# Moving one conditioning chunk from layer 0 to layer 1, and one copy of ScalarE to another place in its queue

**Profiler page.** The page is one execution under the profiler, slowest core; times in us unless marked ns, Lnnn a source line. Parts: engine busy times, 40 slices in busy tenths (PEclk is TensorE's granted clock), DMA queues, the critical chain, the costliest instruction groups (busy, mean ns, idle before and its releaser), DMA issues. The chain is left out here.

```text
span 1878.0 us, 24533 instructions
## 1 busy us (share of the span) xinstructions
PE 1778.8 (95%) x10834; PEld 1350.2 (72%) x10834; DVE 465.8 (25%) x1014; ACT 318.5 (17%) x722; POOL 0.2 (0%) x4
## 2 busy tenths in 40 slices
PE   5999999998998899999999999899999999899997
PEld 3675887886663566666766677688888876788886
DVE  4411225434024221111101245422100134411001
ACT  4110013112214111000000124321100134111000
POOL 0000000000000000000000000000000000000000
PEclk9999999999999999999999999899999999999999
DMA  9353666557799999999999952187644131354430
GB/s 380 156 224 127 237 234 239 196 201 304 286 417 375 381 421 411 420 421 422 421 420 421 414 188 90 51 332 280 234 157 156 69 113 64 121 207 149 155 112 23
DMA packets 61378, 470.84 MB, mean 251 GB/s; under 512 B 7543, under 2 KB 11032, under 8 KB 11864
## 3 DMA queue, kind: packets, MB, share of 16 engines
q1 hardware_dynamic: 60184, 467.98, 64.0%
q10 hardware_dynamic: 1088, 1.28, 0.2%
HBM read 468.19 MB, written 1.05 MB: 250 GB/s over the span
## 5 line engine op out<-in xcount | busy, mean ns | idle before, releaser
L2393 PE MATMUL bank<-hT,ring 128*128 128x256 f32 x1024 | 222.5, 379 | 0.0
L2416 PE MATMUL bank<-second_work,ring 128*128 128x256 f32 x1024 | 221.3, 379 | 0.0
L2416 PEld LDWEIGHTS bank<-second_work,ring 128*128 128x128 f32 x1024 | 194.6, 190 | 26.5
L2393 PEld LDWEIGHTS bank<-hT,ring 128*128 128x128 f32 x1024 | 194.3, 190 | 26.0
L1282 PE MATMUL bank<-hT,ring 128*128 128x256 f32 x672 | 152.9, 384 | 8.2 <-DMA ring<-in_w_ff 5.4
L1282 PEld LDWEIGHTS bank<-hT,ring 128*128 128x128 f32 x672 | 126.7, 191 | 40.9 <-DMA ring<-in_w_ff 12.4
L603 PE MATMUL bank<-hT,ring 128*128 128x256 f32 x704 | 153.5, 379 | 0.0
L603 PEld LDWEIGHTS bank<-hT,ring 128*128 128x128 f32 x704 | 133.5, 190 | 18.9 <-issue 1.2
L1713 PE MATMUL bank<-ring,rowsT 128*32 128x512 f32 x1024 | 120.0, 603 | 0.3
L1282 PE MATMUL bank<-tmp,ring 128*128 128x256 f32 x384 | 87.2, 382 | 7.6 <-DMA ring<-in_w_ff 6.6
L1282 PEld LDWEIGHTS bank<-tmp,ring 128*128 128x128 f32 x384 | 71.7, 190 | 27.3 <-DMA ring<-in_w_ff 13.7
(11 more groups left out here) (458 smaller groups left out, 1686.2 us busy)
## 6 DMA issues: line engine op xcount, KB each, us to landing
ring<-in_expert_w SPq DMA_DIRECT2D x192, 1024.0 KB, 12.6
ring<-in_w_ff SPq DMA_DIRECT2D x96, 1024.0 KB, 5.4
ring<-in_ada_w SPq DMA_DIRECT2D x36, 2048.0 KB, 8.5
ring<-in_w_in SPq DMA_DIRECT2D x27, 1024.0 KB, 8.3
ring<-in_w_in SPq DMA_DIRECT2D x13, 2048.0 KB, 10.9
ring<-in_w_out SPq DMA_DIRECT2D x12, 1024.0 KB, 5.9
ring<-in_ret_w_o SPq DMA_DIRECT2D x2, 2048.0 KB, 8.2
ring<-in_w_out SPq DMA_DIRECT2D x2, 2048.0 KB, 12.6
```

The costliest lines, as they stand in the source:

```text
L2393: mm = pe.matmul(ff_bank(n), w[:, k, (n % 2) * P:(n % 2 + 1) * P], hT[:, k, xs], start=k == 0, stop=k == DT - 1)
L2416: mm = pe.matmul(ff_bank(FT + i), w[:, f, :], W[:, 16 * h + f, :], start=h == f == 0, stop=h == 1 and f == FT // 2 - 1)
```

**Timings so far.**

| | us |
|---|---|
| median of 3 runs (1876.67 to 1880.2) | 1877.49 |
| the profiled execution | 1879.73 |
| its span in the trace | 1878.0 |
| TensorE (PE) busy, 95% of the span | 1778.8 |
| VectorE (DVE) busy, 25% | 465.8 |
| ScalarE (ACT) busy, 17% | 318.5 |

**Task.**

```python
def ada_params(cond, w, b):
    m = jax.nn.silu(cond) @ w + b
    return jnp.split(m, 6, axis=-1)

for l in range(DEPTH_2):
    sh1, sc1, g1, sh2, sc2, g2 = ada_params(c[:, None, :], ada_w[l], ada_b[l])
    h = modulate_2(rms_norm_2(x, norm1_g[l]), sh1, sc1)
    ...
    y_d = diff_post(o_d, diff_subln_g[l], lam_init)      # norm of the differential heads
    y = jnp.concatenate([y_a, y_b, y_c, y_d], axis=-1) @ w_out[l]
    x = x + g1 * y
    h2 = modulate_2(rms_norm_2(x, norm2_g[l]), sh2, sc2)
    x = x + g2 * sq_relu_mlp(h2, w_ff1[l], w_ff2[l])     # relu(h @ w1)**2 @ w2
return rms_norm_2(x, final_g)
```

**Patch.** Chunk 7 (columns 28 to 31, the second half of `sh2`) leaves the first feed-forward product of layer 0. Its weights come between the second and third chunk of layer 1's output projection, its products run after TensorE's partial products of the output projection in layer 1 (before the wait for `post`), and its transpose follows the products of chunk 10. VectorE copies it out and adds its bias between the reciprocal of the second norm and the eight scalings. ScalarE's copy of the last chunk in each of the two layers (chunk 3 in layer 0, chunk 11 in layer 1) moves from behind the eight shifts of the second norm to behind the second of them. The rest of the diff renumbers jobs and counts of semaphores.

```diff
--- before.py
+++ after.py
@@ -181,12 +181,12 @@
                 if section not in in_chunk[l]:
                     in_chunk[l][section] = len(chunks)
                     chunks.append(in2_views[l][section])
-            plan_both(f"out2_{l}", [wide("w_out_2", j, l, n=GW) for j in range(4)],
-                      [wide("ada_w_2", 1, 1)] if l == 0 else [], [0, 1 - l, 0, 0])
+            plan_both(f"out2_{l}", [wide("w_out_2", j, l, n=GW) for j in range(4)], [wide("ada_w_2", (1, 7)[l], 1)],
+                      [0, 1, 0, 0])
             if l == 0:
                 plan_both("ada2_rest", [wide("ada_w_2", j, 1) for j in range(2, 4)], [], [0] * 2)
                 plan_both(f"ff1_{l}", [wide("w_ff1_2", j, l, n=GW) for j in range(16)],
-                          [wide("ada_w_2", j, 1) for j in range(4, 10)], [0] + [0, 1] * 6 + [0] * 3)
+                          [wide("ada_w_2", j, 1) for j in (4, 5, 6, 8, 9)], [0] + [0, 1] * 5 + [0] * 5)
             else:
                 plan_both("ada2_last", [wide("ada_w_2", j, 1) for j in range(10, 12)], [], [0] * 2)
                 plan_both(f"ff1_{l}", [wide("w_ff1_2", j, l, n=GW) for j in range(16)], [], [0] * 16)
@@ -2166,11 +2166,13 @@
             spec = tmp[:, 4:6, :]
             sq = tmp[:, 4:8, :].rearrange("p a (b t) -> p (a b) t", t=T)
 
-            gating = Modulations([(c, mods[2][:, 4 * n + 4:4 * n + 8, :], 1)
-                                  for n, c in enumerate(at["out2_0_beside"] + at["ada2_rest"] + at["ff1_0_beside"])],
+            gating = Modulations([(c, mods[2][:, 4 * n:4 * n + 4, :], 1)
+                                  for n, c in zip((1, 2, 3, 4, 5, 6, 8, 9),
+                                                  at["out2_0_beside"] + at["ada2_rest"] + at["ff1_0_beside"])],
                                  [bank[5], bank[4]], bank[6:8], ada_part, ident)
-            gating_last = Modulations([(c, mods[2][:, 40 + 4 * n:44 + 4 * n, :], 1) for n, c in enumerate(at["ada2_last"])],
-                                      bank[4:6], bank[6:8], ada_part, ident, "last")
+            gating_last = Modulations([(c, mods[2][:, 4 * n:4 * n + 4, :], 1)
+                                       for n, c in zip((7, 10, 11), at["out2_1_beside"] + at["ada2_last"])],
+                                      [bank[5], bank[4]], bank[6:8], ada_part, ident, "last")
 
 
             TILES = [[(s, n, h) for s, n in order for h in range(2)] for order in IN_ORDER]
@@ -2199,7 +2201,7 @@
             def ada_after(l, n):
 
                 m = n - 5
-                return [3 + m // 4] if l == 0 and 0 <= m < 24 and m % 4 == 0 else []
+                return [3 + m // 4] if l == 0 and 0 <= m < 20 and m % 4 == 0 else []
 
             def store(sp):
 
@@ -2363,8 +2365,7 @@
                         pe.wait_ge(S("gated"), 2 * (l + 1))
                         for n in range(3):
                             some(n, (4, 5))
-                        if l == 0:
-                            gating.pe(pe, 0)
+                        (gating, gating_last)[l].pe(pe, 0)
                         for n in range(DT):
                             if n >= 3:
                                 if n % 2 == 0:
@@ -2440,7 +2441,7 @@
                             for n in range(1, 3):
                                 gating.pe(pe, n)
                         else:
-                            for n in range(2):
+                            for n in range(1, 3):
                                 gating_last.pe(pe, n)
                         feed_forward(l)
 
@@ -2512,12 +2513,14 @@
                         nc.scalar.activation(rstd[:, xs], bank[3][:, 0:T], ACT.Sqrt, bias=eps[:, 0:1], scale=1.0 / D)\
                             .then_inc(S("root"), 1)
 
-                    def shifted(mod, sh, count):
+                    def shifted(mod, sh, count, chunks=None):
 
                         for k in range(DT):
                             act.wait_ge(S("scaled"), count + k + 1)
                             nc.scalar.activation(hT[:, k, xs], hT[:, k, xs], ACT.Identity, bias=mod[:, sh + k, 0:1])\
                                 .then_inc(S("h"), 1)
+                            if k == 1 and chunks is not None:
+                                chunks.act(act, 2)
 
                     for l in range(LAYERS):
                         mod = mods[1 + l]
@@ -2544,8 +2547,7 @@
                         act.wait_ge(S("dsum"), l + 1)
                         nc.scalar.activation(dsq, bank[4][:, :].rearrange("p (j t) -> p j t", j=2), ACT.Sqrt,
                                              bias=eps[:, 0:1]).then_inc(S("droot"), 1)
-                        if l == 0:
-                            gating.act(act, 0)
+                        (gating, gating_last)[l].act(act, 0)
 
                         for n in range(DT):
                             act.wait_ge(S("out_out"), DT * l + n + 1)
@@ -2554,12 +2556,8 @@
                         if l == 0:
                             gating.act(act, 1)
                         else:
-                            gating_last.act(act, 0)
-                        shifted(mod, 24, 16 * l)
-                        if l == 0:
-                            gating.act(act, 2)
-                        else:
                             gating_last.act(act, 1)
+                        shifted(mod, 24, 16 * l, (gating, gating_last)[l])
 
                         for n in range(FT):
                             if l == 0 and n == 4:
@@ -2568,9 +2566,9 @@
                                         .then_inc(S("ctx_sq"), 1)
                             act.wait_ge(S("ff1_tile"), FT * l + n + 1)
                             if l == 1 and n == 30:
-                                act.wait_ge(S("last_turned"), 2)
+                                act.wait_ge(S("last_turned"), 3)
                             if l == 0 and n == 30:
-                                act.wait_ge(S("ada_turned"), 9)
+                                act.wait_ge(S("ada_turned"), 8)
                             nc.scalar.activation(W[:, n, :], ff_bank(n), ACT.Relu).then_inc(S("ff1_out"), 1)
                             for c in ada_after(l, n):
                                 gating.act(act, c)
@@ -2601,10 +2599,8 @@
                         all_of(dve, stt(out=gain[:, :, which:which + 1], in0=mod[:, sc:sc + 8, which:which + 1], scalar=1.0,
                                         in1=column(g), op0=ALU.add, op1=ALU.mult))
 
-                    def scaled(count):
-
-                        dve.wait_ge(S("root"), count)
-                        all_of(dve, nc.vector.reciprocal(rstd[:, xs], rstd[:, xs]))
+                    def scaled():
+
                         for k in range(DT):
                             stt(out=hT[:, k, xs], in0=xT[:, k, :], scalar=gain[:, k, 0:1], in1=rstd[:, xs], op0=ALU.mult,
                                 op1=ALU.mult).then_inc(S("scaled"), 1)
@@ -2734,14 +2730,19 @@
                             residual(l, ff_bank(n), 2, n).then_inc(S("out_out"), 1)
                             add_square(2 * l, n - 1)
                         gain_of(mods[1 + l], 32, col("norm2_g_2", 8 * l, 8))
-                        scaled(2 * l + 1)
+                        dve.wait_ge(S("root"), 2 * l + 1)
+                        all_of(dve, nc.vector.reciprocal(rstd[:, xs], rstd[:, xs]))
+                        if l == 1:
+                            gating_last.dve(dve, 1)
+                            dve.wait_ge(S("last_added"), 1)
+                            all_of(dve, add_ada_bias(mods[2], 28, 32, col("ada_b_2", 76, 4)))
+                        scaled()
                         if l == 0:
                             for n in range(1, 3):
                                 gating.dve(dve, n)
                         else:
-                            for n in range(2):
-                                gating_last.dve(dve, n)
-                            dve.wait_ge(S("last_added"), 2)
+                            gating_last.dve(dve, 2)
+                            dve.wait_ge(S("last_added"), 3)
                             all_of(dve, add_ada_bias(mods[2], 40, 48, col("ada_b_2", 88, 8)))
 
                         for n in range(FT):
@@ -2750,8 +2751,9 @@
                             for c in ada_after(l, n):
                                 gating.dve(dve, c)
                             if l == 0 and n == FT - 2:
-                                dve.wait_ge(S("ada_added"), 9)
-                                all_of(dve, add_ada_bias(mods[2], 16, 40, col("ada_b_2", 64, 24)))
+                                dve.wait_ge(S("ada_added"), 8)
+                                all_of(dve, add_ada_bias(mods[2], 16, 28, col("ada_b_2", 64, 12)),
+                                       add_ada_bias(mods[2], 32, 40, col("ada_b_2", 80, 8)))
                             if l == 0 and n == 6:
                                 dve.wait_ge(S("ctx_sq"), 2)
                                 for j, m in enumerate((4, 2, 1)):
```

(4 more changed lines are left out.)

**Outcome.** Change in run time: -0.35%.

The kernel after takes 1870.13 us (median of 8 runs, 1864.62 to 1872.2), the kernel before 1877.08 us in the same number of runs (1871.01 to 1882.12). The ratio is 0.9965 with a 95% interval of 0.995 to 0.998, so the change saves about 6.6 us (3.8 to 9.4 us). The profiled execution of after took 1868.66 us with a span of 1866.9 us, 11.1 us under the span of before. Its granted clock over the whole span was 0.986, as before.

What follows compares the result with a forecast made beforehand. TensorE was taken to bound this part of the kernel, busy in nearly all of the second block. Savings of 2.05 + 1.9 = about 4.0 us off 1877.5 us gave 1873.5 us, within 1871.3 to 1875.9 us.

Steps and rivals of the forecast that it cites:

- The chunk leaves layer 0: Layer 0's feed-forward: a chunk with its transpose holds back the next weight product; 2.05 us saved by taking it out.
- The chunk in layer 1's wait: Layer 1's wait for the heads' norm: the moved chunk takes 1.85 us, fits TensorE's idle 2.68 us, costs nothing.
- ScalarE's copy behind the second shift: Before layer 1's feed-forward: the last transpose starts near 1643.65 us instead of 1645.58 us; 1.9 us saved.
- The way to a slower end: Last 2 MB chunk, issued near 1623 us, lands near 1649: TensorE idles some 8 us, kernel 1881.5 us; slower 0.04.
- The chances: Whole kernel: faster by over 0.2% 0.52, within 0.2% 0.44, slower 0.04; the gain sits at the 3.75 us bound.

**Why the prediction fell short.**

The prediction was 1873.5 us, 4.0 us under before, with a range down to 1871.3 us. Measured were 1870.13 us, 6.6 us under before by the ratio of 0.9965 (3.8 to 9.4 us). The direction was right and the size too small; the median lies outside the range.

The main cause of the outcome is that three costs of TensorE, which is busy in 95% of the span, are gone in the trace of after: 2.15 us of a conditioning chunk in layer 0's feed-forward, 2.0 us of waiting for ScalarE's copy ahead of layer 1's feed-forward, and 1.69 us that half the clock cost behind an idle wait. They sum to 5.8 us. The first two were in the prediction; the third was not. From the forecast's own start, 1877.5 us, a saving of 5.8 us leads to 1871.7 us, inside the range. Of the 1.5 us from there to the measured 1870.13 us, 0.4 are that the kernel before itself measured 1877.08 us; no trace shows a cause for the other 1.1 us, which are smaller than the scatter of the runs.

**The chunk leaves layer 0: 2.05 us forecast, 2.15 us measured.** The mechanism was right. The size was read from one chunk and its transpose, and missed 0.10 us by which the weight products around it were slower (13.91 us for 64 between two chunks, 13.81 us for 64 uninterrupted).

**The chunk in layer 1's wait: "It costs nothing". This is the step that failed.** The forecast took the idle 2.68 us as a free place and put the effect of filling it at nothing. The chunk does fit (1.96 us, where the forecast had 1.85), and the output products began no later, with 0.79 us of the wait left. But the wait had a price beyond its 2.68 us. In before the granted clock fell from 1.00 to 0.50 behind it, and the products up to the sum of squares took 22.72 us instead of 21.03 us. With the wait filled, the clock stayed at 1.00.

The fall doesn't come every time. In three traces of the kernel before it came twice behind this wait and once behind the idle 2.53 us ahead of layer 1's feed-forward, and cost 1.69 us each time. Of all traces taken, the clock fell behind four of five waits here that were idle for 2.68 us, and behind none of 11 that were filled until 0.96 us or less were idle (three in layer 1, eight at the same place in layer 0). With the chunk of the kernel after moved right behind the wait, TensorE idled 2.68 us again, and the chunk took 3.51 us instead of 1.96. A faster order of the loads is ruled out as the reason: in one trace of the unchanged kernel before these products ran at full clock in 20.12 us.

So the 1.69 us belong to both parts of the change, since each closes one of two waits behind which the clock fell. With the first wait alone closed, the clock fell behind the second in one trace (four useless products in the first wait of the kernel before) and behind neither in another (the kernel after with ScalarE's copy put back). With the second alone closed it fell behind the first in both traces.

The page of the profile does not show this price as a wait, and its row of clocks in 40 slices is too coarse for 3 us. But the timeline of before had it: the 92 output products took 21.81 us in layer 1, and the same 92 took 20.12 us in layer 0, where a chunk already filled the wait:

```profile
1208.01 1.96 PE L346 MATMUL bank<-ring,cond_pair 128*32 128x128 f32 x64
1210.76 20.12 PE L2346 MATMUL bank<-tmp,ring 128*128 128x256 f32 x92 [0.79 <-DVE tmp L2729]
```

The forecast looked at the layer that changed and not at the layer that already had the change.

**ScalarE's copy behind the second shift: 1.9 us forecast, 2.0 us measured.** The mechanism was right. With the copy's move alone the stretch from the sum of squares to the feed-forward fell from 7.72 to 5.33 us. With the chunk's move alone it grew to 8.13 us, by the 0.41 us of VectorE's copy and bias. Together they give 5.73 us. Layer 0 lost nothing by its own moved copy: it reached its feed-forward 5.26 us behind the sum of squares in both kernels.

**The way to a slower end: a late 2 MB load.** It was feared that chunk 11, the last, which can now be issued only later, would land too late. Its load was issued at 1614.27 us, 17.9 us ahead of its products, which began at 1632.12 us with no wait ahead of them.

**The chances.** Faster by over 0.2% had 0.52 and came, at 0.35%. With the lost clock counted, the sum of 5.8 us would have been clear of the bound of 3.75 us (0.2% of the time).

What stays open is the last 0.8 us between 5.8 us and the 6.6 us of the ratio, which lies inside the interval. The kernel before had a lower median in the later rounds (1875.45 us in 25 runs, 1875.32 in 13), against which 1870.13 us would be 5.3 and 5.2 us less; the kernel after was not timed again beside them. The timings alone don't separate the parts either: the chunk's move alone gave a ratio of 0.9988 (0.9972 to 1.0004), the copy's alone 0.9989 (0.9972 to 1.0006). It is their traces that do.

**What to carry to other kernels.**

An idle stretch of TensorE of 2.5 to 2.7 us can cost more than its own length, since the work behind it may run at half the clock while it counts as busy. So ask the windows for the granted clock behind each idle stretch, or compare the same group of products in another layer. To collect the gain for certain, close all such waits: with only the first one filled, the clock fell behind the second in one of two traces, and then the sum of the stretches was that of before. In an in-order queue, place a short copy that another engine needs ahead of the long row of work that nobody waits for yet. And when single changes are worth 2 us in a time that scatters by over 10 us (1871.01 to 1882.12 for the kernel before), read them from the lengths of stretches, which repeated to within 0.02 us wherever the clock did the same. And take more than one trace: a single trace of before couldn't have shown that the fall changes its place.

**What the runs showed of the hardware.**

The same wait doesn't always have the same consequence. Behind the idle 2.68 us of layer 1 the clock fell in four of five traces, and behind the idle 2.53 us further on in two of five. In two of the three others it had fallen at the first wait; in the last, with the first wait filled, it fell at neither. No trace shows a fall at both. The Trainium skill, page "TensorE: Matmul & The Clock Gate", section "What's actually happening", says that the hardware's look at the engine's activity runs free of the kernel, so that the point of a change varies from run to run. The traces agree: in one trace of the unchanged kernel before the fall came behind the other wait, and the other two had it about 1.2 and 1.0 us behind the end of the first (by clocks of 0.85 over the first 1.7 us and 0.79 over the first 1.8 us of the products).

The fall needn't come at once. In the first trace of before TensorE resumed at 1615.30 us at full clock. The window of 1.7 us from there has a granted clock of 0.85, which is 0.50 in its last 0.5 us, so the clock fell about 1.2 us after the engine was busy again; in the kernel with the chunk behind the wait it had fallen when the first product began. Either way it cost about the same: 1.69 us in the products of before, and 3.51 - 1.96 = 1.55 us in the chunk. Where it was in force the granted clock read 0.50, that is 1.2 GHz.
